# Attention bias as a factor after the exponential, and scan chunks emitted in overlapping phases

## The edit

In the attention the bias table gets an exponential once after its load; the scores are scaled and exponentiated by ScalarE straight from PSUM, and GpSimd multiplies by the table. In the scan the function for one chunk becomes a generator with three phases (loads and preparations; segments and output; state update and combination), and the first phase of the next chunk is emitted between the second and the third of the current one. The gate input `zt` moves from the two `bigb` buffers to the three `big` buffers.

```diff
--- before.py
+++ after.py
@@ -713,6 +713,7 @@
                             bt, bt_b = big.next()
                             bt3 = bt[:].rearrange("p c t -> p (c t)")[:, 0:nloc * 128].rearrange("p (t q) -> p t q", q=128)
                             P.dma('sp', 'dma_start', out=bt3, in_=btab[cls, hd, 0:nloc].rearrange("t k q -> k t q"), w=[bt_b])
+                            P.op('act', 'activation', out=bt3, in_=bt3, func=AF.Exp, r=[bt_b], w=[bt_b])
                         for ti, tile in enumerate(alltiles):
                             ps_, ps_b = K.ps()
                             P.op('pe', 'matmul', ps_[:, 0:N], lhsT=kT[R, tile * 128:(tile + 1) * 128], rhs=qT[R, q0:q0 + N],
@@ -721,9 +722,10 @@
                             pts[(hh, ti)] = (pT, pT_b)
                             if cls is not None and ti < nloc:
                                 ssb, ssb_b = t512.next()
-                                P.op('dve', 'scalar_tensor_tensor', out=ssb[:, 0:N], in0=ps_[:, 0:N], scalar=0.125,
-                                     in1=bt3[:, ti, :], op0=ALU.mult, op1=ALU.add, r=[ps_b, bt_b], w=[ssb_b])
-                                P.op('act', 'activation', out=pT[:, 0:N], in_=ssb[:, 0:N], func=AF.Exp, r=[ssb_b], w=[pT_b])
+                                P.op('act', 'activation', out=ssb[:, 0:N], in_=ps_[:, 0:N], func=AF.Exp, scale=0.125,
+                                     r=[ps_b], w=[ssb_b])
+                                P.op('pool', 'tensor_tensor', out=pT[:, 0:N], in0=ssb[:, 0:N], in1=bt3[:, ti, :], op=ALU.mult,
+                                     r=[ssb_b, bt_b], w=[pT_b])
                             else:
                                 P.op('act', 'activation', out=pT[:, 0:N], in_=ps_[:, 0:N], func=AF.Exp, scale=0.125,
                                      r=[ps_b], w=[pT_b])
@@ -895,7 +897,7 @@
                     t0_, ys2_, ysb_b_ = pend_yf.pop(0)
                     P.dma('sp', 'dma_start', out=YF_d[t0_:t0_ + 128, :], in_=ys2_, r=[ysb_b_], w=[YF_b])
 
-            def chunk(t0, d, final):
+            def chunk_gen(t0, d, final):
                 lhs_seg = Mgt if d == 0 else Mlt
                 rhs_msk = Mle if d == 0 else Mge
                 xt, xt_b = bigb.next()
@@ -926,6 +928,7 @@
                          r=[bcT_b], w=[pg_b])
                 P.op('dve', 'tensor_tensor', out=Gm, in0=pg[:].rearrange("p (g i) -> p g i", i=128),
                      in1=rhs_msk.unsqueeze(1).to_broadcast([128, 4, 128]), op=ALU.mult, r=[pg_b, cst_b], w=[Gm_b])
+                yield
                 ysb, ysb_b = big.next()
                 ys2 = ysb[:].rearrange("p c t -> p (c t)")
                 def seg_part(g, hq):
@@ -986,8 +990,8 @@
                 yf, yf_b = big.next()
                 yf2 = yf[:].rearrange("p c t -> p (c t)")
                 P.dma('sp', 'dma_start', out=yf2, in_=YF_d[t0:t0 + 128, :], r=[YF_b], w=[yf_b])
-                zt, zt_b = bigb.next()
-                zt2 = zt[:].rearrange("p c t -> p (c t)")
+                zt, zt_b = big.next()
+                zt2 = zt[:].rearrange("p c t -> p (c t)").bitcast(BF16)[:, 0:2048]
                 P.dma('sp', 'dma_start', out=zt2, in_=ZT_d[t0:t0 + 128, :], r=[ZT_b], w=[zt_b])
                 P.op('pool', 'tensor_tensor', out=ys2, in0=ys2, in1=yf2, op=ALU.add, r=[yf_b], w=[ysb_b])
                 P.op('dve', 'tensor_tensor', out=yf2.rearrange("p (h q) -> p h q", q=64), in0=x3,
@@ -1001,6 +1005,16 @@
                 P.op('dve', 'reciprocal', out=ssq[:, 2:3], in_=ssq[:, 1:2], r=[ssq_b], w=[ssq_b])
                 P.op('act', 'activation', out=ys2, in_=ys2, func=AF.Copy, scale=ssq[:, 2:3], r=[ssq_b], w=[ysb_b])
                 P.dma('auto', 'dma_start', out=GT_d[t0:t0 + 128, :], in_=ys2, r=[ysb_b], w=[GT_b])
+
+            def sweep(items):
+                gens = [chunk_gen(*a) for a in items]
+                next(gens[0])
+                for i, g in enumerate(gens):
+                    next(g)
+                    if i + 1 < len(gens):
+                        next(gens[i + 1])
+                    for _ in g:
+                        pass
 
             def init_state(seq_is_lat, d):
                 if not seq_is_lat:
@@ -1036,14 +1050,12 @@
                 lat = (si == 4)
                 nchk = L // 128
                 init_state(lat, 0)
-                for c in range(nchk):
-                    chunk(s0 + c * 128, 0, False)
+                sweep([(s0 + c * 128, 0, False) for c in range(nchk)])
                 flush_yf()
                 if not lat:
                     out_state(si, 0)
                 init_state(lat, 1)
-                for c in reversed(range(nchk)):
-                    chunk(s0 + c * 128, 1, True)
+                sweep([(s0 + c * 128, 1, True) for c in reversed(range(nchk))])
                 if not lat:
                     out_state(si, 1)
             P.barrier()
```

## What the kernel has to compute

```python
# NA, latent tokens: local keys with a bias, context keys without one
s_loc = q @ k_loc * scale + bias          # masked keys: -1e30
s_ctx = q @ k_ctx * scale
p = softmax(concat([s_loc, s_ctx]))
o = p_loc @ v_loc + p_ctx @ v_ctx

# SSD, chunks of 128 tokens, 32 heads of 64, state 128, forward and backward
scores = (C_i . B_j) * exp(segment sums of dt * A)     # within the chunk
y_diag = scores @ (x * dt)
y_off  = C @ h_in * exp(a_cum)                          # from the state before
h_out  = h_in * exp(a_total) + B^T @ (x * dt * decay_to_end)
y = rms_norm((y_f + y_b + x * D) * silu(z), norm_w)
```

## The kernel as it stood

| quantity | value |
|---|---|
| median of 3 runs | 9251.17 us (9204.31 to 9279.6) |
| profiled execution, its own time | 9202.19 us |
| its span on the slowest core | 9200.6 us (cores: 9164.2 to 9200.6) |
| PE (TensorE) busy | 5271.2 us, 57% |
| DVE (VectorE) busy | 3450.4 us, 38% |
| ACT (ScalarE) busy | 2442.9 us, 27% |
| POOL (GpSimd) busy | 1524.9 us, 17% |

### Its profile

How to read it: one execution, slowest core, us unless ns; L and a number is a source line. 1 busy time by engine, 2 the same in 40 slices (tenths; PEclk the granted TensorE clock), 3 DMA queues, 4 the chain that set the end, 5 groups by cost and what they waited for, 6 DMA issues and landing times.

```text
span 9200.6 us, 122538 instructions; the slowest of 8 cores (9164.2 to 9200.6 us)
## 1 busy us (share of the span) xinstructions
PE 5271.2 (57%) x32960; PEld 3480.8 (38%) x32960; DVE 3450.4 (38%) x6779; ACT 2442.9 (27%) x5895; POOL 1524.9 (17%) x1408
## 2 busy tenths in 40 slices
PE   2777744776545555779556444455333467776444
PEld 2346633433433444534454222222111353465334
DVE  1331133223556665221111455566555113311333
ACT  0440122332322332232222222222222334401221
POOL 1000011000000001200000454455444220000110
PEclk5888877887555556889778666666566788888776
DMA  9441111444222222235222212222122214311101
GB/s 172 59 63 43 50 42 32 85 102 105 77 77 78 79 79 74 66 79 111 56 53 63 77 63 79 74 62 68 67 75 72 90 54 59 64 43 49 42 30 55
DMA packets 925470, 636.46 MB, mean 69 GB/s; under 512 B 321536, under 2 KB 884864, under 8 KB 912512
## 3 DMA queue, kind: packets, MB, share of 16 engines
q1 hardware_dynamic: 545856, 397.04, 14.4%
q0 software_dynamic: 181184, 107.76, 8.7%
q10 hardware_dynamic: 197760, 123.81, 4.3%
HBM read 512.25 MB, written 217.58 MB: 79 GB/s over the span
## 4 chain that ended last, share of the span: by engine, by line
PE 44%; DVE 19%; ACT 12%; issue 11%; DMA 10%; POOL 3%; DVEq 1%; ACTq 1%; SPq 0%; POOLq 0%
PE ps L183 44%; DVE t L183 7%; DVE arena L183 6%; ACT arena L183 5%; DVE big L183 4%; DMA bigb<-XBC_d 3%; ACT big L183 3%; POOL arena L183 2%; DVE stat L183 2%; DMA arena<-ada_w 1%; ACT t L183 1%; DMA ZT_d<-bigb 1%; POOL big L183 1%; ACT L183 1%; DVEq L180 1%
## 5 line engine op out<-in xcount | busy, mean ns | idle before, releaser
L183 PE MATMUL ps<-arena 128*128 128x512 bf16 (+4 forms) x11712 | 2111.0, 328 | 1205.8 <-DVE arena L183 419.5
L183 PEld LDWEIGHTS ps<-arena 128*128 128x128 bf16 (+1 forms) x11712 | 1056.5, 103 | 2504.4 <-issue 1719.0
L183 PE MATMUL ps<-bigb,arena 128*128 128x256 bf16 x8928 | 1092.5, 287 | 749.6 <-DVE bigb L183 436.8
L183 PEld LDWEIGHTS ps<-bigb,arena 128*128 128x128 bf16 x8928 | 903.6, 102 | 930.7 <-issue 779.9
L183 PE MATMUL ps<-big,cst_sb 128*128 128x256 f32 x1728 | 557.3, 493 | 601.0 <-ACT big L183 582.9
L183 PEld LDWEIGHTS ps<-big,cst_sb 128*128 128x128 f32 x1728 | 434.4, 258 | 716.0 <-issue 631.1
L183 PE MATMUL ps<-arena,cst_sb 128*128 128x512 f32 x768 | 587.8, 872 | 136.9 <-POOL arena L183 131.9
L183 POOL TENSOR_TENSOR X<-X,t 128x256 f32<-128x256 f32 x384 | 278.3, 725 | 2152.4 <-DVE t L183 2124.3
L183 POOL TENSOR_TENSOR arena<-t,cst_sb 128x512 f32<-128x512 f32 x384 | 460.0, 1211 | 544.6 <-PE ps L183 333.9
L183 ACT ACTIVATE t<-ps,PV 128x256 f32<-128x256 f32 x576 | 260.3, 470 | 1042.1 <-PE ps L183 1042.1
L183 DVE TENSOR_TENSOR arena<-arena 128x512 bf16<-128x512 f32 x384 | 449.1, 1189 | 152.8 <-ACT arena L183 144.7
(11 more groups left out here) (86 smaller groups left out, 5865.1 us busy)
## 6 DMA issues: line engine op xcount, KB each, us to landing
big<-btab SPq DMA_DIRECT2D x192, 320.0 KB, 3.6
arena<-ada_w POOLq DMA_DIRECT2D x24, 1024.0 KB, 11.6
arena<-conv_w_in POOLq DMA_DIRECT2D x96, 256.0 KB, 7.0
C_d<-t ACTq DMA_DIRECT2D x192, 128.0 KB, 1.8
big<-C_d SPq DMA_DIRECT2D x24, 1024.0 KB, 6.6
bigb<-XT_d SPq DMA_DIRECT2D x48, 512.0 KB, 3.5
YF_d<-big SPq DMA_DIRECT2D x24, 1024.0 KB, 5.1
big<-YF_d SPq DMA_DIRECT2D x24, 1024.0 KB, 5.4
```

The lines of the kernel that those rows point to most:

```text
L183: ins = getattr(eng, fn[0])(*fn[1], **fn[2])
```

## Timing with the edit

Run time went up by 1.2%.

| quantity | before | after |
|---|---|---|
| median of 26 runs each | 9315.41 us | 9409.14 us |
| ratio after to before, 95% interval (see below) | 1 | 1.0116 (1.0072 to 1.0159) |
| profiled execution, span of core 0 | 9183.2 us | 9258.0 us |
| granted clock of core 0 | 0.734 | 0.728 |

What follows compares the result with a forecast made beforehand. Nothing saturated: time is a loop of waits through four in-order engines, per attention block and scan chunk. 9251 - 20 (attention) - 130 (scan) gives about 9100 us; predicted 9105, 8980 to 9230 in 8 of 10 cases.

Steps and rivals of the forecast that it cites:

- The scan, forecast -130 us: Scan: next chunk's first phase fills VectorE's 6.2 us a chunk wait for GpSimd; 3.5 us for each of 38 chunk pairs.
- The early products of GpSimd: Scan: part of the gain is lost because GpSimd and VectorE run together; no separate size given.
- The shared big buffers: Scan: gated input shares three big buffers, so a chunk's output store must land before the next writes; no separate size.
- The attention, forecast -20 us: Attention: exponentials start with the scores, GpSimd's products wait behind the output store; 8.2 to 9.3 us a block, -20 us.
- The rival that was named: GpSimd's 1216 products take 0.75 us each: attention +260 us, scan -130, kernel 9380 us; slower by over 1% given 0.08.

## Looking back

### Why the prediction was wrong

The forecast was 9105 us, a gain on 9251 us; measured was 1.0116 times the time before. Its sum had two terms.

**The scan, forecast -130 us, measured +62.** The step that failed is this: VectorE waits 6.2 us a chunk for GpSimd's state products, and the next chunk's first phase fills that wait. The size of the wait was right, its place was not. It is three waits of 2.06 us between the four state sums of one chunk, while the first phase is emitted ahead of the first sum, where VectorE had no wait at all. Each engine works strictly in program order, so work emitted ahead of the first sum can't slip into a gap that comes after it. In the trace of the changed kernel the first sum moved from 0.60 to 3.65 us after the last output sum, the three waits stayed, and VectorE fell idle for 3.37 us behind the chain.

**The main cause.** Three VectorE operations of the next chunk (the small product, xdt 2.29 us, Gm 0.68 us) stand in front of the state update. Before, they ran behind it, and most of their time there was time in which VectorE would have waited anyway, until the next chunk's first segment had come through GpSimd, TensorE and ScalarE; so at a forward seam moving them had at most 2.0 us to win and 3.05 to lose. With the scan part alone the scan took 2129.5 us; with these three operations moved back behind the state update, and everything else of the scan part left in place, it took 2052.4 us, against 2072.6 before. This accounts for all of the scan's loss, since moving them back gave 77 us where the scan part alone had lost 57. The 20 us that remain are the net worth of all the rest of the scan part (early loads, matmuls and exponential, with the slower products of the next paragraph against them), not 130.

**The early products of GpSimd.** The forecast mentioned that the two engines slow each other but gave it no price of its own; it only took 3.5 us a chunk instead of 6.2. With the loads early, GpSimd's segment products meet VectorE's three large operations at the end of a backward chunk: those go from 2.29 to about 2.95 us, so from the first of them to ScalarE's square it takes 9.16 us instead of 7.17, 2.0 us more a chunk. From the square to the next chunk's first segment product the change gave 2.9 us back (11.36 to 8.47). The slow products remain in the kernel with the operations moved back, so they are not the 77 us; they may be why its gain is 20 us only, but no run took them away.

**The shared big buffers.** The forecast had a chunk's store land before the next one writes. It costs nothing that shows: VectorE's writes of the next output wait for TensorE alone, 6.3 us in all in 400 us of the backward scan after, 8.7 before.

**The attention, forecast -20 us, measured +22.** The mechanism held, and the size was off by 42 us. ScalarE starts 0.49 us after the scores, and GpSimd is held by the store in its queue until the last block is normalised. Its first product starts 1.14 us after the normalisation, where the forecast had the moment at which ScalarE had started before (0.47 us after it); the store itself takes 0.58 us of the queue. A product took 0.42 us (4.17 for ten) where 0.48 was estimated, and a block 8.85 us, inside the 8.2 to 9.3 of the forecast, but 0.09 above the 8.76 before, where -20 us for 128 blocks is 0.16 below. The four blocks of each pair of heads at the two ends, with eight products instead of ten, lost about 0.4 us each; together this is about the 22 us. That the store was worth the whole gain was not seen as such: with the store issued one block later the same products gave a block of 6.66 us and an attention of 1236.0 us, 202 less than before.

**The rival that was named** (GpSimd's small products take 0.75 us each, the scan still gives its 130, and the kernel ends at 9380 us) came near the total, which is about 9358 us as 1.0116 times 9251, but by luck: the products were cheaper than forecast, and the scan gave nothing. The rival with the weight should have been the scan's own order.

### What to carry to other kernels

Before work is moved into a wait of an in-order engine, find the instruction that ends that wait and check that the work lands directly ahead of it, in program order: a wait summed over a group of instructions doesn't say whether it lies before the first or between them. Where the waits lie between parts of one update, look first for an object that is tracked too coarsely (tracking the state in four parts took the unchanged scan from 2072.6 to 1739.4 us here), and move loads and matmuls ahead separately from the work of the engine that ends the chain. And when an operation moves to another engine, read what else stands in that engine's queue: a store that waits for the end of the last block made a move worth 202 us into a loss of 22.

### What the runs showed of the hardware

GpSimd and VectorE slow each other when both work on SBUF. In the backward scan VectorE's operation on 128x2048 with two SBUF inputs took 2.29 us before the change, alone, and 2.95 after it, with GpSimd's segment products beside it, and GpSimd's 128x512 product took 1.06 and 1.84 us on average. VectorE's sums that read PSUM stayed at 0.69 us, also where a GpSimd product ran beside them. The Trainium skill, Advanced Engine Details and Errata, section GPSIMD Details, says that the two share a read and a write interface, and that GpSimd conflicts with VectorE instructions that have two SBUF inputs; the trace agrees.

GpSimd's sum of 128x2048 in fp32 took 4.50 us, and VectorE's operations of that size 2.29 us undisturbed. The Trainium skill, GPSIMD Engine Reference, section Performance versus the Vector engine, gives 4497 and 2293 ns; the trace agrees. GpSimd's short product of 128x128 took 0.42 us back to back in the attention, more than a quarter of the 1.04 us that a product of 128x512 took undisturbed in the scan. If the time grows evenly with the size, that leaves a fixed part of about 0.2 us each, an estimate worked out from these two.
